# Chunk stage of a recurrent block: the fill in another order, values turned by transposition

## The edit

Chunk 0's preparation, and the lists of the fill, are written out ahead of the steps, which now start at 0. The first triangle is stored ahead of the zeroing of the DRAM areas; the triangle has two DRAM areas. The triangles of chunks 0 and 1 are stored and fetched ahead of the first inverse; those of chunk 2 and later come behind the inverse of the chunk before them, chunk 3's behind `fetch_inverse(2)`. VectorE has the key products of chunk 0 ahead of its first inversion and all of `small_blocks(2)` ahead of step 0. In step 0 the first gate product moves forward. `turn_v` uses a transposition in place of a product with the identity, and writes rows 0 to 63 where it wrote 64 to 127; `u`, the keys and the halves of `bk` change places with it.

```diff
 def sync(sp):
     def keep_low(n):
         sp.wait_ge(low_r.h, n + 1)
-                if n:
-                    sp.wait_ge(lane_in.h, 16 * n)
+                if n >= 2:
+                    sp.wait_ge(lane_in.h, 16 * (n - 1))
...
-            sp.wait_ge(zero_r.h, 4)
+            keep_low(0)
+            sp.wait_ge(zero_r.h, 1)
             rest = (C // W) * LANE * H // P - KT * C
             for t in (k.inv_kept, k.turned_kept):
...
-            for c in range(-3, CHUNKS - 2):
-                if c + 3 < CHUNKS:
-                    keep_low(c + 3)
-                    fetch_lanes(c + 3)
-                if c == -3:
...
-                else:
-                    keep_inverse(c + 2)
-                    fetch_inverse(c + 2)
+            fetch_lanes(0)
+            keep_low(1)
+            fetch_lanes(1)
...
+            for n in range(CHUNKS):
+                keep_inverse(n)
+                fetch_inverse(n)
+                if 1 <= n < CHUNKS - 1:
+                    keep_low(n + 1)
+                    fetch_lanes(n + 1)
...
 def vector(dve):
             products(1)
-            dve.wait_ge(scaled_v.h, 2)
+            keys(0, 0)
+            keys(0, 1)
+            small_blocks(0)
+            last_blocks(0)
+            products(2)
+            small_blocks(1)
+            last_blocks(1)
+            products(3)
+            small_blocks(2)
             steps(dve, step)
...
 def tensor(pe):
                 for m in range(KT):
-                    last = mm(pair_ps[C:P, m // 4, (m % 4) * P:(m % 4) * P + P], r.vv[:, m, n * C:n * C + C], k.ident[:],
-                              start=True, stop=True)
+                    last = nc.tensor.transpose(pair_ps[0:C, m // 4, (m % 4) * P:(m % 4) * P + P],
+                                               r.vv[:, m, n * C:n * C + C], k.ident[:])
...
+                if c == 0:
                     turn_bk(n)
-                if c == 0:
                     turn_v(n)
                     chain_u(c, q)
+                    l_products(3)
                     chain_s(c, q)
                     quads(n, 0)
+                    gate(c)
+                    keep(8)
                     times_x(n, p, 0)
                     x_times(n, p, 0)
...
+            l_products(0)
+            turn_bk(0)
+            keep(8)
+            l_products(1)
+            turn_v(0)
+            keep(8)
+            quads(0, 0)
+            keep(8)
+            quads(0, 1)
+            keep(8)
+            a_v(0, 0)
+            keep(32)
+            l_products(2)
+            keep(24)
             steps(pe, step)
```

More of the change, by code:

```diff
@@ L111, in setup @@
     k.res_kept = nc.dram_tensor("res_kept", [P, KT, T], F32).ap()
-    k.low_kept, k.inv_kept, k.turned_kept = (nc.dram_tensor(n, [H, (C // W) * LANE], F32).ap()
-                                             for n in ("low_kept", "inverse_kept", "inverse_turned_kept"))
+    kept = lambda name: nc.dram_tensor(name, [H, (C // W) * LANE], F32).ap()
+    k.low_kept = [kept(f"low_kept{q}") for q in range(2)]
+    k.inv_kept, k.turned_kept = kept("inverse_kept"), kept("inverse_turned_kept")
     return k
@@ L2613, in vector @@
         dve.wait_ge(self.kk_r.h, 2 * KT)
-        nc.vector.tensor_tensor(r.ch.bk0[:, :, 1, :], r.kk_in[:, :, 0:C], r.ch.w_inv[:], ALU.mult)
+        nc.vector.tensor_tensor(r.ch.bk0[:, :, 0, :], r.kk_in[:, :, 0:C], r.ch.w_inv[:], ALU.mult)
         dve.wait_ge(k.pads.h, 16)
@@ L2671, in gpsimd @@
         pool.wait_ge(self.kk_r.h, 2 * KT)
-        nc.gpsimd.tensor_tensor(r.ch.bk0[:, :, 0, :], r.aa[:, :, 0:C], r.ch.w_inv[:], ALU.mult).then_inc(r.ch.scaled_p.h, 1)
+        nc.gpsimd.tensor_tensor(r.ch.bk0[:, :, 1, :], r.aa[:, :, 0:C], r.ch.w_inv[:], ALU.mult).then_inc(r.ch.scaled_p.h, 1)
     def tensor(self, pe, second_sums):
@@ L2967, in steps @@
         def steps(eng, step):
-            for c in range(-3, CHUNKS):
-                step(c, c + 1, c % 2, 0 <= c, 0 <= c + 1 < CHUNKS)
+            for c in range(CHUNKS):
+                step(c, c + 1, c % 2, c + 1 < CHUNKS)
         res_in, g_in, g_split, gate_d, gate_r = (
@@ L2988, in keep_low @@
                 sp.wait_ge(low_r.h, n + 1)
-                if n:
-                    sp.wait_ge(lane_in.h, 16 * n)
+                if n >= 2:
+                    sp.wait_ge(lane_in.h, 16 * (n - 1))
                 for half in range(2):
-                    sp.dma_start(by_heads(k.low_kept, half), low[n % 3][half_rows(half), :, :]).then_inc(low_out.h, 16)
+                    sp.dma_start(by_heads(k.low_kept[n % 2], half), low[n % 3][half_rows(half), :, :]).then_inc(low_out.h, 16)
             def fetch_lanes(n):
@@ L2997, in fetch_lanes @@
                     sp.wait_ge(inv_r.h, 2 * (n - 2) + 1)
-                sp.dma_start(square(lane_low[n % 2]), by_lanes(k.low_kept)).then_inc(lane_in.h, 16)
+                sp.dma_start(square(lane_low[n % 2]), by_lanes(k.low_kept[n % 2])).then_inc(lane_in.h, 16)
             def keep_inverse(n):
@@ L3021, in sync @@
                 sp.dma_start(flat_t[:, KT * C:KT * C + rest], zeros[:, 0:rest]).then_inc(inv_in.h, 16)
-            for c in range(-3, CHUNKS - 2):
-                if c + 3 < CHUNKS:
-                    keep_low(c + 3)
-                    fetch_lanes(c + 3)
-                if c == -3:
[L3027 to L3031, removed]
-                else:
-                    keep_inverse(c + 2)
-                    fetch_inverse(c + 2)
+            fetch_lanes(0)
+            keep_low(1)
+            fetch_lanes(1)
+            sp.wait_ge(scaled_v.h, 1)
+            sp.dma_start(r.g_raw[:, 0, :, :], g2.src(0, 0)).then_inc(g_in.h, 16)
+            for at in range(0, P, G_REST):
+                sp.dma_start(r.g_raw[at:at + G_REST, 1, :, :], g2.src(0, 1)).then_inc(g_in.h, 16)
+            sp.wait_ge(inv_in.h, 64)
+            for n in range(CHUNKS):
[4 more added lines that the diff above has]
+                    fetch_lanes(n + 1)
             sp.wait_ge(quad.h, 2 * CHUNKS)
@@ L3046, in decays, with lower @@
                 if n > 1:
-                    nc.scalar.activation(bk[(n - 1) % 3][:, :, 1, :], chunk(r.kk_in, n - 1), ACT.Copy).then_inc(bk_r.h, 1)
+                    nc.scalar.activation(bk[(n - 1) % 3][:, :, 0, :], chunk(r.kk_in, n - 1), ACT.Copy).then_inc(bk_r.h, 1)
                 nc.scalar.activation(ch.w_ext[:, :, 1:C + 1], chunk(r.gs, n), ACT.Exp, scale=DECAY)
                 nc.scalar.activation(ch.w_inv[:], chunk(r.gs, n), ACT.Exp, scale=-DECAY).then_inc(exps.h, 1)
-            def step(c, n, q, chain, prep):
+            def lower(n):
+                act.wait_ge(lps.h, n + 1)
+                nc.scalar.activation(low[n % 3][:], l_ps, ACT.Copy).then_inc(low_r.h, 1)
@@ new lines, in keys_turned, with values_turned @@
+            def keys_turned(n, p):
+                act.wait_ge(tb_d.h, n + 1)
+                nc.scalar.activation(bkt[p][:].rearrange("p m a c -> p (m a) c"),
+                                     pair_ps.rearrange("p b (m c) -> p (b m) c", c=C), ACT.Copy).then_inc(bkt_r.h, 1)
+            def values_turned(n, p):
+                act.wait_ge(tv_d.h, n + 1)
+                nc.scalar.activation(uv[p][0:C, :, :].rearrange("p (two m) c -> p m two c", two=2),
+                                     pair_ps[0:C].rearrange("p b (m two c) -> p (b m) two c", two=2, c=C), ACT.Copy)\
+                    .then_inc(uvv_r.h, 1)
@@ new lines, in end_decay, with gate_out, av_out @@
+            def end_decay(n, p):
+                nc.scalar.activation(w_end[p][:], r.gs[:, :, ds(n * C + C - 1, 1)], ACT.Exp,
+                                     scale=DECAY).then_inc(wend_r.h, 1)
+            def gate_out(c):
+                act.wait_ge(gate_d.h, c + 1)
+                nc.scalar.activation(chunk(r.gs, c), gate_ps.rearrange("p (m c) -> p m c", c=C), ACT.Copy)\
+                    .then_inc(gate_r.h, 1)
+            def av_out(n, p):
+                act.wait_ge(av_d.h, n + 1)
+                nc.scalar.activation(av[p][:], a_ps, ACT.Copy).then_inc(av_r.h, 1)
@@ L3052, in step @@
+            def step(c, n, q, prep):
                 p = 1 - q
-                if c + 3 < CHUNKS:
-                    act.wait_ge(lps.h, c + 4)
-                    nc.scalar.activation(low[c % 3][:], l_ps, ACT.Copy).then_inc(low_r.h, 1)
+                if c + 3 < CHUNKS and c:
+                    lower(c + 3)
                 if prep:
[L3057 to L3060, removed]
@@ L3061, in step @@
-                if 1 < c + 4 < CHUNKS:
+                    keys_turned(n, p)
+                if c + 4 < CHUNKS:
                     decays(c + 4)
@@ L3064, in step @@
                     act.wait_ge(scaled_p.h, CHUNKS)
-                    nc.scalar.activation(bk[(CHUNKS - 1) % 3][:, :, 1, :], chunk(r.kk_in, CHUNKS - 1), ACT.Copy).then_inc(bk_r.h, 1)
+                    nc.scalar.activation(bk[(CHUNKS - 1) % 3][:, :, 0, :], chunk(r.kk_in, CHUNKS - 1), ACT.Copy).then_inc(bk_r.h, 1)
                 if prep:
[L3067 to L3074, removed]
```

(137 more changed lines are left out.)

## The program it belongs to

```python
def step(S, inp):
    r_t, w_t, k_t, v_t, a_t, b_t = inp
    sa = jnp.einsum('bhij,bhj->bhi', S, a_t)
    S = (S * w_t[:, :, None, :] + sa[..., None] * b_t[:, :, None, :]
         + v_t[..., None] * k_t[:, :, None, :])
    return S, jnp.einsum('bhij,bhj->bhi', S, r_t)
...
S0 = jnp.zeros((B, N_HEADS, HEAD_DIM, HEAD_DIM), jnp.float32)
_, y = lax.scan(step, S0, seq_in)
```

## The kernel as it stood

| | |
|---|---|
| time, median of 3 (lowest to highest) | 1512.23 us (1511.02 to 1512.6) |
| the profiled execution: its time, its span | 1514.68 us, 1513.0 us |
| TensorE matmul, weight load | 1436.7 us (95%), 1322.3 us (87%) |
| VectorE, ScalarE, GpSimd | 1033.1 us (68%), 739.6 us (49%), 93.5 us (6%) |
| first product of the chunk stage (`l_products`) starts | 878.15 us |
| last gate product of the chunk stage starts | 1061.87 us |
| the same span in the 20 us from 960 us: TensorE, VectorE | 17.54 us, 16.08 us |

### Profiler output for the unedited kernel

The page is one execution under the profiler, slowest core; times in us unless marked ns, Lnnn a source line. Parts: engine busy times, 40 slices in busy tenths (PEclk is TensorE's granted clock), DMA queues, the critical chain, the costliest instruction groups (busy, mean ns, idle before and its releaser), DMA issues.

```text
span 1513.0 us, 30344 instructions
## 1 busy us (share of the span) xinstructions
PE 1436.7 (95%) x12931; PEld 1322.3 (87%) x12931; DVE 1033.1 (68%) x1463; ACT 739.6 (49%) x1071; POOL 93.5 (6%) x120
## 2 busy tenths in 40 slices
PE   6999999999999999998999967999799999999997
PEld 5898898999999999998999756889467898899986
DVE  5667577588844787577868665776678884488732
ACT  4555465445532455457588532433454553255422
POOL 3010011000030000000000231110000000000010
PEclk9999999999999999999999977999999999999999
DMA  4212221423433333555222232332333343334331
GB/s 126 67 57 63 64 70 50 113 84 98 123 92 100 92 92 88 158 162 173 83 74 77 70 85 47 60 57 40 113 84 98 98 123 104 95 85 112 86 96 56
DMA packets 283990, 136.78 MB, mean 90 GB/s; under 512 B 65449, under 2 KB 278593, under 8 KB 283601
## 3 DMA queue, kind: packets, MB, share of 16 engines
q1 hardware_dynamic: 283552, 134.77, 32.4%
q10 hardware_dynamic: 304, 0.08, 0.0%
HBM read 124.33 MB, written 10.49 MB: 89 GB/s over the span
## 4 chain that ended last, share of the span: by engine, by line
PE 74%; DVE 11%; ACT 6%; issue 3%; DMA 3%; POOL 1%; SPq 0%; DVEq 0%; POOLq 0%; ACTq 0%
PE psg L1882 25%; PE psx L1723 13%; PE psg L1723 11%; PE psg L2688 6%; PE psg L590 2%; DVE w_lo L136 2%; PE psx L590 2%; PE psg L618 2%; PE psg L674 1%; ACT rest_hi L330 1%; PE psx L3334 1%; DVE rest_lo L429 1%; DVE sum_lo L446 1%; ACT rest L316 1%; ACT w_hi L132 1%
## 5 line engine op out<-in xcount | busy, mean ns | idle before, releaser
L132 ACT ACTIVATE w_hi<-w_raw 128x1024 fp32r<-128x1024 f32 (+1 forms) x122 | 141.9, 1164 | 209.8 <-PE psg L1882 148.1
L1882 PE MATMUL psg<-mid_hi_l,w_hi 128*128 128x264 f32 (+1 forms) x720 | 232.8, 323 | 2.3 <-DVE w_lo L136 1.3
L1882 PE MATMUL psg<-mid_lo_l,w_hi 128*128 128x264 f32 (+1 forms) x720 | 231.6, 322 | 0.0
L1882 PE MATMUL psg<-mid_hi_l,w_lo 128*128 128x264 f32 (+1 forms) x720 | 231.0, 321 | 0.0
L136 DVE TENSOR_TENSOR w_lo<-w_raw,w_hi 128x1024 fp32r<-128x1024 f32 (+1 forms) x121 | 165.0, 1365 | 77.5 <-ACT w_hi L132 77.0
L1882 PEld LDWEIGHTS psg<-mid_hi_l,w_hi 128*128 128x128 f32 x720 | 135.3, 188 | 14.1 <-DVE w_lo L136 2.0
L1882 PEld LDWEIGHTS psg<-mid_lo_l,w_hi 128*128 128x128 f32 x720 | 135.3, 188 | 10.5 <-issue 0.2
L1882 PEld LDWEIGHTS psg<-mid_hi_l,w_lo 128*128 128x128 f32 x720 | 135.4, 188 | 10.3
L2688 PE MATMUL psg<-x_hi,w_hi 128*128 128x264 f32 (+1 forms) x320 | 99.7, 312 | 7.9 <-DVE w_lo L136 7.9
L2688 PE MATMUL psg<-x_lo,w_hi 128*128 128x264 f32 (+1 forms) x320 | 98.8, 309 | 0.0
L2688 PE MATMUL psg<-x_hi,w_lo 128*128 128x264 f32 (+1 forms) x320 | 98.7, 309 | 0.0
(11 more groups left out here) (518 smaller groups left out, 4336.1 us busy)
## 6 DMA issues: line engine op xcount, KB each, us to landing
w_raw<-in_w_ffn_out_dram SPq DMA_DIRECT2D x40, 704.0 KB, 4.7
w_raw<-in_w_qkv_dram SPq DMA_DIRECT2D x24, 512.0 KB, 3.7
w_raw<-in_w_rkv_dram SPq DMA_DIRECT2D x24, 512.0 KB, 3.9
x_raw_l<-in_w_ffn_in_dram SPq DMA_DIRECT2D x18, 512.0 KB, 4.1
x_raw_l<-in_w_ffn_in_dram SPq DMA_DIRECT2D x36, 256.0 KB, 4.7
w_raw<-in_w_ffn_in_dram SPq DMA_DIRECT2D x16, 512.0 KB, 3.8
y_raw_l<-in_w_ffn_in_dram SPq DMA_DIRECT2D x16, 512.0 KB, 4.0
y_raw_l<-in_w_ffn_in_dram SPq DMA_DIRECT2D x32, 256.0 KB, 4.5
```

The source lines that it names most:

```text
L132: k.nc.scalar.activation(k.w_hi[j][:, 0:kt, :], k.raw[j][:, 0:kt, :], ACT.Copy).then_inc(k.hi_ready[j].h, 1)
L1882: done = k.nc.tensor.matmul(self.bank(i, c), w[:, t, :], x, start=t == 0 and n == 0, stop=t == count - 1 and n == 2)
```

## A guess before measuring

The prediction took a loop of TensorE and VectorE to bound the steady steps; 6.1 us saved in steps 1 to 7 and 2.8 us lost in the fill gave -3.3 us, 1508.9 us, range 1503.0 to 1515.0 us.

## On the chip

New time over old: 1.0159, so slower.

| | before | after |
|---|---|---|
| time, median (4 executions each) | 1512.41 us | 1536.73 us (1534.17 to 1537.88) |
| ratio, 95% interval | | 1.0159 (1.0141 to 1.0176) |
| profiled execution: time, span | 1514.68 us, 1513.0 us | 1534.17 us, 1532.4 us |
| the stage, first `l_products` to the load of the kept residual | 183.98 us | 207.07 us |
| period at which the inverses of chunks 3 to 7 are stored | 17.94 us | 21.00 us |

The change made the kernel slower by 24.3 us. The stage runs from 878.15 to 1062.13 us before and from 877.10 to 1084.17 us after. The period is a quarter of the time from the store of chunk 3's inverse to that of chunk 7's: 951.34 to 1023.11 us before, 957.00 to 1040.99 us after.

The account below looks back on a forecast made before the run.

Parts of the forecast that it names:

- the transposition saves 0.87 us a step: Turning of the values in steps 1 to 7: 1.89 us becomes 1.02 us, nearly all of the saving passing through VectorE.
- the fill gives no gain: Fill before the steps: first inversion at 889.5 us against 888.3, second `chain_u` at 952 against 949.2, 2.8 us lost.
- the term of the sum for steps 1 to 7: Steady steps of the chunk stage: 0.87 us saved in each of seven steps, 6.1 us in all.
- the chain of the inverse's store, the triangle's store and its lane fetch: Chunk 3 in the fill: 3.3, issues 2.6, 3.3 and 2.8, 12 us behind chunk 2's last block, ahead of VectorE's next update.
- one way to a slower kernel: Steps 0 and 1 both at half clock as TensorE idles twice: some 7 us more, 1516 us; chance of slower 0.2.

## Looking back

### Why the prediction was wrong

The forecast was 1508.9 us, 3.3 us faster; measured were 1536.73 us, 24.3 us slower.

The main cause is the order in which SyncE issues the transfers. The change issues the triangle of chunk n+1 behind the store and fetch of the inverse of chunk n. SyncE waits for each transfer's condition in its own order, so a triangle that had been ready for 15.7 us (copied by 968.55, stored from 984.26 us) stood behind an inverse that VectorE had yet to compute; before the change the same triangle's store was issued 0.02 us after its copy. And VectorE, also in order, could not go on to the next step before that triangle was back in lanes. Two round trips through DRAM and VectorE's own work became one loop of about 21 us, where a step, from the store of one inverse to that of the next, had taken 17.94 us. Two runs show it from both sides: with only this order put into the kernel before, the time rose from 1512.02 to 1535.25 us and the time of a step to 21.02 us; with only this order taken out of the changed kernel, the time fell from 1536.73 to 1501.48 us and the time of a step to 16.88 us.

The Trainium skill says in "DMA: Bandwidth & Descriptors", section "Anatomy of one DMA — SWDGE (gpsimd) path", that DMA engines do not wait on semaphores: any such wait happens on the issuing sequencer before dispatch. The 15.7 us, here with SyncE as the issuer, agree with it. The same page of the Trainium skill, section "Two DMAs through the same engine are not ordered", adds that a transfer that reads what an earlier one wrote has to wait for the earlier one's completion; here each such wait cost 3.3 to 4.5 us from the start of a store's issue to that of its fetch in the steps of the changed kernel.

Step by step:

- That the transposition saves 0.87 us a step, and that nearly all of it passes through, was right about the loop of TensorE and VectorE: the link took 0.99 us in place of 1.89, and with the old order put back into the changed kernel, a step took 16.88 us with the transposition and 17.73 with the product. Over the whole kernel that came to 4.7 us (1501.48 against 1506.15), not the full 6.1 of seven steps. In the changed kernel as timed, that loop no longer set the step, and the saving was not to be seen.
- That the fill gives no gain was right for the changed kernel: VectorE's first inversion was put at 889.5 us and came at 888.92, the second `chain_u` at 952 us and came at 953.28. Measured from the first product of the stage, the second `chain_u` (`chain_u(1)`) moved from 71.06 to 76.18 us, so 5.1 us were lost there rather than 2.8. The loss is not one of the new fill as such: with the old order put back, the same fill took 65.34 us to that point, 5.7 us less than before the change.
- The step that failed is the term of the sum for steps 1 to 7, a saving of "7 x 0.87 = 6.1 us": it assumed that the loop of TensorE and VectorE would set the steps after the change too. The forecast had seen the chain of the inverse's store, the triangle's store and its lane fetch behind VectorE's last blocks, had added it up to 12 us, and had counted it once, for chunk 3, as if it belonged to the fill. But the loop in the code is the same for every chunk from 2 on; in the step measured these transfers took 14.42 us and VectorE 7.22, 21.64 us together. From `chain_u(1)` to the end of the stage the kernel before took 112.92 us (949.21 to 1062.13) and the changed one 130.89 us (953.28 to 1084.17): 18.0 us longer where 6.1 us less was forecast. This one term holds 24.1 of the 27.8 us between forecast and measurement.
- The forecast had named one way to a slower kernel, that TensorE's waits would leave steps 0 and 1 at half clock. It was not the one. Falls of the clock came, but with TensorE's waits filled with products, which brought the clock back to 1.00 in three of the four stretches looked at, the time was 1537.71 us, against 1536.73 us without.

What made the error easy is that the new sequence of calls, inverse, triangle, inverse, triangle, looks like the old one written from another place. The old list also alternates. The difference is which triangle stands between which inverses: before, the triangle of chunk n+1 ahead of the inverse of chunk n, now behind it.

### What to carry to other kernels

Where one engine issues the transfers of two pipelines, write down for each transfer when its data is ready and who waits for it, over a whole steady step, and close the loop: if a result that is needed next stands behind one that is computed in the same step, the two latencies add up in every step. A delay found in the fill of a software pipeline should be asked at once whether the steady loop has it too. And a saving on one engine can be booked only after the new loop time through the other engines, the issuing one included, is found to be shorter.

### What was not expected of the hardware

- With the order put back, the changed kernel came out at 1501.48 us, below the 1502 expected; with the order put back and the values turned by a product again it was 1506.15 us, 0.9965 of before (0.9950 to 0.9980). The rest of the change, the fill with chunk 0's work and the early gate product, is thus worth something too, once it is not hidden. In the trace of the latter most of it lies ahead of the second `chain_u`, 67.24 us from the first product of the stage where it was 71.06 before; which part of the fill brings how much was not tried.
- Round trips vary from step to step within one execution: in the changed kernel's chain of waits the store of an inverse took from 2.60 us (908.01) to 3.87 us (1019.97) to land, and the lane fetch from 2.54 us (1051.64) to 4.34 us (945.38). Before the change, with TensorE and VectorE setting the step, such differences vanished in the slack: from a triangle's store to its lane fetch it took 3.29 us in one step (963.08 to 966.37) and 4.37 in the next (981.03 to 985.40), and the steps took 17.94 and 17.95 us. In the loop of transfers they set the period, which ranged from 19.39 us (957.00 to 976.39) to 22.20 us (976.39 to 998.59).
